# Mamba-2 chunks: the masked segment sums are made by TensorE instead of VectorE and TensorE

## The chip, the cores and the metric

The kernel runs on all 8 cores of one Trainium2 chip. Each core computes one prompt of 2048 tokens and 16 samples of one token; the cores exchange nothing. The metric is the device time of the slowest core in microseconds (us).

## The reference

Two layers run over each sequence. Layer 0 has two branches: A (a gated linear recurrence) and B (Mamba-2). The change touches branch B alone, and in it the chunked scan with 128 tokens a chunk, 16 heads of 64 channels in 2 groups of 8 heads:

```python
acs = jnp.cumsum(dtc * a_neg.reshape(G_B, hg), axis=2)
tri = jnp.tril(jnp.ones((qc, qc), bool))
seg = jnp.where(tri[:, :, None, None], acs[:, :, :, None] - acs[:, :, None], -jnp.inf)
cb = jnp.einsum('bctgn,bcsgn->bctsg', cc, bc)
wts = cb[..., None] * jnp.exp(seg) * dtc[:, :, None]
y_diag = jnp.einsum('bctsgh,bcsghp->bctghp', wts, xc)
a_last = acs[:, :, -1]
st = jnp.einsum('bcsgn,bcsgh,bcsghp->bcghpn', bc, jnp.exp(a_last[:, :, None] - acs) * dtc, xc)
# scan over chunks: s_start of each chunk, s <- exp(a_last) * s + st
y_off = jnp.einsum('bctgn,cbghpn,bctgh->bctghp', cc, s_start, jnp.exp(acs))
y = (y_diag + y_off).reshape(Bsz, lp, H_B, HD_B)[:, :L]
```

For a pair of tokens s <= t of a chunk and a head, `seg` is the sum of dt * a over the tokens after s up to t. For s > t the weight must be 0. Afterwards y gets a skip term, is multiplied by silu(z), normalised over each group and projected.

## The kernel before

Each core takes its 2048 prompt tokens in two passes (`ps` 0 and 1) of 1024, and each pass runs branch A, branch B, a seam (the rest of the output projection and the embedding gate), layer C (HGRN2), and a second seam. The samples ride along at some places.

Branch B of a pass has 8 chunks (`j`) times 2 groups (`g`). The code counts these 16 units with m = 2 j + g. For every unit the engines do, by the names of the code:

- TensorE: `xt` (5 transposes of x and B into PSUM, L963, and the scores B C^T, L964), `seg` (L971), `S` (the chunk's contribution to the state, L991), `yo` (from the running state, L1007), `yd` (8 heads, two products of 64 columns each, L1000 and L1001), `yt` (4 transposes, L1014), and for every even m `z` (the gate's projection for both groups, 16 products of 512 columns, L981).
- ScalarE: copies of `xt` to SBUF, `seg` (the exponential of the segment sums into `Ee`, L1536), `z` (silu), `sb` (the state in bf16), `sq` (squares and the root of the norm), `yt` (copy to `mixT`). Silu and the exponential need different activation tables, so there are two table loads for two units.
- VectorE: `rm` (the decay rows, L2005), `xd` (x times dt, twice), `w` (the score mask `cbm`, L2010, and the product on `Ee`, L2014), `s2` (state update, two steps), `y1` (two additions), `yz` (times silu(z)) and `yn` (norm).

The segment sums are made like this. VectorE multiplies the mask `mle` (1 where s' <= t) by dt * a of each head into `Rm`, 128 x 1024 in bf16. TensorE multiplies it by the mask `mgtB` (1 where s' > s), so that the sum over s' has the tokens after s up to t. That sum is exponentiated; where s > t it is 0, its exponential 1, and the mask in `cbm` removes it.

The order of all engines is written by hand. `b_order` makes one list for each engine: a step of unit m stands at m + its offset in `CHUNK_B`, and the lists are sorted by that number. Only the order on each engine follows from the numbers, no time. Among the units stand the steps of `OUT_B` and `ONCE_B`: `op` and `oa` (the eight blocks of the output projection of branch A's half, L909, and their additions to `hT`, L1954), `oq` and `ob` (four products of branch B's half for the first 512 tokens, L1034, and their additions, L1971), `dec` (three sums that only need dt, L931), `zs` (the samples' z), `dI` (diagonal matrices, L1987), `pt` and `hq`.

PSUM has 8 banks. `seg`, `z`, `op`, `oq`, `zs` and `pt` take turns on two pairs (group P), and each waits until the step two turns before has been read. `xt` has one bank (X), which VectorE's `w` empties. `S` and `yt` share one bank (T): `yt` waits until `s2` has read `S`, and the next `S` until ScalarE has copied `yt`. `xd` and `s2` wait for `xt`, `S` and `dec`; `yn` waits for `sq`.

The state is carried in `Sssm`; the weights come by DMA into a ring, and the first output block waits for `ab_w_out`.

Of the kernel before, what the change touches and what calls it, by code (L numbers as in the profile page):

```python
# [382 lines left out]
def write_program(counts):  # L383
# [5 lines left out]
    with ExitStack() as es:  # L389
# [333 lines left out]
        def tensor_program():  # L723
# [1047 lines left out]
        def vector_program():  # L1771
            V = nc.vector

            def setup():
# [4 lines left out]
                dve.wait_ge(*k_con.at("gt"))  # L1779
                V.tensor_copy(out=mgtB[:], in_=mgt[:]).then_inc(*d_con.up("mgtB"))  # L1780
# [813 lines left out]
```

## Time and profile before

| | us |
|---|---|
| median of 3 runs (1977.31 to 1989.73) | 1985.23 |
| the profiled execution | 1983.48 |
| its span, first to last instruction of the slowest core | 1982.1 |
| spans of the eight cores | 1960.5 to 1982.1 |
| TensorE busy | 1570.0 (79%) |
| VectorE busy | 1319.0 (67%) |
| ScalarE busy | 1160.2 (59%) |
| GpSimd busy | 320.4 (16%) |

The mean granted TensorE clock of the slowest core is 0.912 of full speed (2.4 GHz). The chain of work that ended last is 47% TensorE, 18% VectorE, 14% issue (time in which an engine waited for nothing that the profile shows), 8% ScalarE, 8% DMA.

The phases of branch B lie at about 209 to 388 us (pass 0) and 1155 to 1324 us (pass 1). The page's busy shares are averages over phases with different limits, so the phase of the change has to be read by itself. In the rows below, PE is TensorE, DVE is VectorE, ACT is ScalarE. A matmul's duration holds a tail that overlaps the next one; what a matmul costs in a row of them is the distance between two starts. A row "x16" merges 16 instructions. What ended the idle time ahead of a row stands in square brackets.

### The profile page before, as it was taken

What the parts mean: (1) busy time and instruction counts of PE and PEld (TensorE: products, weight loads), DVE (VectorE), ACT (ScalarE), POOL (GpSimd) and SP (SyncE); (2) the same over time, 40 slices, a digit from 0 to 9 for tenths busy, and PEclk for the clock granted to TensorE, in tenths of its full rate; (3) what the DMA queues carried; (4) which work ended last, traced back from release to release, by engine and by line L of the source; (5) the groups of instructions that cost most, each with busy time, mean ns of one, the idle gap of its engine ahead of it and who ended that gap; (6) DMA issues with size and microseconds to landing.
All of it is one profiled execution on the core that took longest, in us unless ns stands there. A gap on an engine that the chain in (4) does not pass through costs nothing.

```text
span 1982.1 us, 31535 instructions; the slowest of 8 cores (1960.5 to 1982.1 us)
## 1 busy us (share of the span) xinstructions
PE 1570.0 (79%) x10475; PEld 860.2 (43%) x10650; DVE 1319.0 (67%) x2000; ACT 1160.2 (59%) x1682; POOL 320.4 (16%) x265
## 2 busy tenths in 40 slices
PE   4899776776877798869689986677788788987587
PEld 4344343333544454444434433333455454554344
DVE  3566599743887866974545569964587776787645
ACT  3688456632765645653458855653476775577323
POOL 1000000000565554600000000000111101111000
PEclk9899887896999899879989998789998989998698
DMA  9032620245676576535602361033566556656422
GB/s 193 12 49 38 96 44 1 33 53 64 103 107 107 97 127 98 110 72 131 149 1 31 55 117 22 1 56 52 64 129 128 118 128 107 112 124 139 96 38 87
DMA packets 230866, 162.92 MB, mean 82 GB/s; under 512 B 8547, under 2 KB 222863, under 8 KB 230646
## 3 DMA queue, kind: packets, MB, share of 16 engines
q0 software_dynamic: 114448, 80.26, 30.9%
q1 hardware_dynamic: 116262, 80.66, 15.3%
q8 instruction: 89, 1.46, 0.3%
q14 instruction: 67, 0.55, 0.1%
HBM read 205.65 MB, written 35.82 MB: 122 GB/s over the span
## 4 chain that ended last, share of the span: by engine, by line
PE 47%; DVE 18%; issue 14%; ACT 8%; DMA 8%; POOL 4%; DVEq 1%; SPq 0%; ACTq 0%; another core or an unknown queue 0%; POOLq 0%
PE pb L739 16%; PE pb L1034 5%; PE pb L1077 5%; PE pb L909 5%; DMA s_S<-sbs 4%; PE pb L1206 3%; DMA wb<-ab_w_out 2%; PE pb L853 2%; DVE c_U L2254 2%; DVE c_B L2193 2%; PE pb L879 1%; ACT sq L1348 1%; PE pb L728 1%; DVE xnT L1820 1%; DMA bss<-s_S 1%
## 5 line engine op out<-in xcount | busy, mean ns | idle before, releaser
L739 PE MATMUL pb<-xnT,wb 128*128 128x512 bf16 x2364 | 563.9, 393 | 11.9 <-DVE hs_lm L2215 3.1
L739 PEld LDWEIGHTS pb<-xnT,wb 128*128 128x128 bf16 x2432 | 240.4, 101 | 304.1 <-issue 52.1
L1034 PE MATMUL pb<-mixT,wb 128*128 128x512 bf16 x499 | 125.2, 409 | 16.3 <-DVE mixT L2288 8.1
L909 PE MATMUL pb<-mixT,wb 128*128 128x512 bf16 x499 | 116.7, 390 | 19.3 <-DMA wb<-ab_w_out 13.4
L1206 PE MATMUL pb<-wb,xnT 128*128 128x256 bf16 x1024 | 124.7, 283 | 2.0 <-ACT rstd L1373 2.0
L1077 PE MATMUL pb<-xnT,wb 128*128 128x512 bf16 x499 | 123.5, 389 | 2.6 <-DVE hT L1971 1.6
L2336 POOL DMA_DIRECT2D wb<-c_w_in x64 | 57.8, 908 | 389.8 <-PE pb L728 185.6
L1206 PEld LDWEIGHTS pb<-wb,xnT 128*128 128x128 bf16 x1024 | 103.7, 102 | 22.5 <-issue 2.1
L2077 DVE TENSOR_TENSOR plesg<-plesg,pb 128x512 f32<-128x512 f32 x64 | 44.0, 687 | 91.5 <-ACT plesg L1601 86.8
L1601 ACT ACTIVATE plesg<-pb 128x512 f32<-128x512 f32 x64 | 38.1, 597 | 103.5 <-PE pb L1077 99.7
L2254 DVE SCALAR_TENSOR_TENSOR c_U<-c_U,c_sce,pb 128x128 f32<-128x128 f32 x224 | 77.7, 347 | 23.3
L1971 DVE TENSOR_TENSOR hT<-hT,pb 128x1024 f32<-128x1024 f32 x32 | 39.0, 1219 | 80.0 <-PE pb L1034 80.0
L2193 DVE TENSOR_TENSOR_SCAN c_B<-onesF,c_g 128x1024 f32<-128x1024 f32 x32 | 74.7, 2335 | 26.3 <-ACT c_g L1670 26.3
L1571 ACT CAST xnT<-hT 128x1024 bf16<-128x1024 f32 x32 | 33.4, 1045 | 98.1 <-DVE hT L1971 98.1
L1034 PEld LDWEIGHTS pb<-mixT,wb 128*128 128x128 bf16 x512 | 52.3, 104 | 84.9 <-issue 36.6
L909 PEld LDWEIGHTS pb<-mixT,wb 128*128 128x128 bf16 x512 | 50.1, 100 | 80.5 <-issue 27.3
L2336 POOL DMA_DIRECT2D wb<-ab_w_in x18 | 15.8, 886 | 414.5 <-PE pb L728 229.9
L1735 ACT ACTIVATE c_osq<-pb 128x1024 bf16<-128x1024 f32 x32 | 32.8, 1024 | 73.5 <-PE pb L1256 73.4
L1077 PEld LDWEIGHTS pb<-xnT,wb 128*128 128x128 bf16 x512 | 50.1, 99 | 58.4 <-issue 7.6
L1954 DVE TENSOR_TENSOR hT<-hT,pb 128x1024 f32<-128x1024 f32 x32 | 38.9, 1217 | 52.8 <-PE pb L909 52.8
L1685 ACT CAST vtm<-pb 128x1024 bf16<-128x1024 f32 x32 | 32.3, 1008 | 66.0 <-PE pb L1206 66.0
L981 PE MATMUL pb<-wb,xnT 128*128 128x512 bf16 x248 | 64.4, 414 | 7.1 <-DVE hT L1971 3.8
(338 smaller groups left out, 3500.3 us busy)
## 6 DMA issues: line engine op xcount, KB each, us to landing
wb<-c_w_in POOLq DMA_DIRECT2D x64, 512.0 KB, 10.4
wb<-ab_w_in POOLq DMA_DIRECT2D x18, 1024.0 KB, 12.6
hs_S<-sc SPq DMA_DIRECT2D x32, 512.0 KB, 5.8
cs<-hs_S SPq DMA_DIRECT2D x32, 512.0 KB, 3.8
xin<-xp SPq DMA_DIRECT2D x4, 2048.0 KB, 14.5
wb<-ab_w_out POOLq DMA_DIRECT2D x8, 1024.0 KB, 14.7
wb<-ple_gate POOLq DMA_DIRECT2D x8, 1024.0 KB, 9.4
s_S<-sbs SPq DMA_DIRECT2D x32, 256.0 KB, 4.6
```

Of the source, the lines that this page charges most:

```text
L739: i = T.matmul(pb[:, 512 * u:512 * u + 512], lhsT=wt[:, kc, fcol:fcol + 128], rhs=xnT[:, kc, 512 * u:512 * u + 512], start=kc == 0, stop=k ...
L853: i = T.matmul(pb[:, t0:t0 + 512], lhsT=dgB[s][:, kk, :], rhs=bx[s][:, t0 + kk:t0 + kk + 512], start=kk == 0, stop=kk == 3)
L909: i = T.matmul(pb[:, t0:t0 + 512], lhsT=w[:, k, (c % 4) * 128:(c % 4) * 128 + 128], rhs=mixT[:, slots[k], t0:t0 + 512], start=k == 0, stop ...
L981: i = T.matmul(pb[:, 512 * gg:512 * gg + 512], lhsT=xnT[:, kc, cs], rhs=wz[:, kc, :], start=kc == 0, stop=kc == 7)
L1034: i = T.matmul(pb[:, 512 * c:512 * c + 512], lhsT=w[:, k, f0:f0 + 128], rhs=mixT[:, slot(k), 512 * u:512 * u + 512], start=k == 0, stop=k ...
L1077: i = T.matmul(pb, lhsT=weight(key)[:, kc, (c % 4) * 128:(c % 4 + 1) * 128], rhs=xnT[:, kc, 512 * u:512 * u + 512], start=kc == 0, stop=kc ...
L1206: i = T.matmul(pb[:, j * 256:(j + 1) * 256], lhsT=xnT[:, kc, t0:t0 + 128], rhs=wv[:, kc, :], start=kc == 0, stop=kc == 7)
L1971: V.tensor_tensor(out=h2, in0=h2, in1=pb.rearrange("p (c t) -> p c t", t=512), op=ALU.add).then_inc(*d_out.up(name, ps, 1, c2, u))
L2077: V.tensor_tensor(out=plesg[c % 2][:], in0=plesg[c % 2][:], in1=pb, op=ALU.mult).then_inc(*d_ple.up(ps, layer, u, c, 0))
L2193: V.tensor_tensor_scan(out=c_B[s][:], data0=onesF[:, 0:1].to_broadcast([128, TH]), data1=c_g[s][:, 0:TH], initial=0.0, op0=ALU.mult, op1=A ...
L2254: V.scalar_tensor_tensor(out=c_U[:, j, :], in0=c_U[:, j - 1, :] if j else Sc[:, h, :], scalar=c_sce[s][:, j:j + 1], in1=pb[:, j * 128:(j + ...
L2336: G.dma_start(out=weight(key), in_=src).then_inc(*w_in[PLACES[done][0]].up(key))
```

## The change

TensorE now makes the whole segment sum, and the mask with it. Let a(s') be dt * a at token s'. The sum over s' <= t minus the sum over s' <= s is the wanted one. Per half unit (4 heads) TensorE accumulates in the same PSUM bank:

1. `mleB` as weights with `dtaN` (minus a, in bf16) as moving operand, each head's column repeated 128 times: minus the sum up to s. 512 columns.
2. For each of 4 heads, `dtaB` (a in bf16), one column repeated 128 times as weights, with `mleB` moving: the sum up to t. 128 columns each.
3. `identB` as weights with `never` moving, the same 128 x 128 table for each head: 0 where s <= t and -1e30 where not. 512 columns.

The exponential of that is 0 where s > t, so neither `Rm` nor `cbm` is made. `w` multiplies `Ee` directly by the scores in PSUM. Four small VectorE instructions once per pass (`dm`) make `mleB`, `never`, `dtaB`, `dtaN`. The step `seg` now waits for `dm` only. The offsets of the tables are new too.

```diff
 CHUNK_B = {
-    "pe": {"xt": -1.2473, "seg": -1.1874, "S": -0.2122, "yo": -0.0049, "yd": 0.0395, "yt": 2.2438},
...
+    "pe": {"seg": -1.0262, "xt": -0.8848, "S": 0.1364, "yd": 0.8621, "yo": 0.867, "yt": 2.8792},
...
 ONCE_B = {
...
-    "dve": {"dI": -0.9},
+    "dve": {"dm": -3.5571, "dI": -2.6387},
 }
...
                     elif st == "seg":
                         pb = bank.take_pair("P", "seg", ps, m)
                         pe.wait_ge(*bank.emptied(0))
                         pe.wait_ge(*bank.emptied(1))
-                        pe.wait_ge(*d_Rm.at(ps, m))
+                        pe.wait_ge(*d_dm.at(ps))
                         for q in range(2):
-                            i = T.matmul(pb[:, 512 * q:512 * q + 512], lhsT=mgtB[:], rhs=Rm[g][:, 4 * q:4 * q + 4, :].rearrange("p h t -> p (h t)"), start=True, stop=True)
+                            p4 = pb[:, 512 * q:512 * q + 512].rearrange("p (h t) -> p h t", t=128)
+                            T.matmul(p4, lhsT=mleB[:], rhs=dtaN[:, j, 8 * g + 4 * q:8 * g + 4 * q + 4].unsqueeze(2).to_broadcast([128, 4, 128]), start=True, stop=False)
+                            for h in range(4):
+                                hh = 8 * g + 4 * q + h
+                                T.matmul(p4[:, h, :], lhsT=dtaB[:, j, hh:hh + 1].to_broadcast([128, 128]), rhs=mleB[:], start=False, stop=False)
+                            i = T.matmul(p4, lhsT=identB[:], rhs=never[:].unsqueeze(1).to_broadcast([128, 4, 128]), start=False, stop=True)
                         i.then_inc(*p_seg.up(ps, m))
...
+                    if st == "dm":
+                        dve.wait_ge(*d_dt.at(ps, 1))
+                        V.tensor_copy(out=mleB[:], in_=mle[:]).then_inc(*d_dm.up(ps, "le"))
+                        V.tensor_scalar(out=never[:], in0=mle[:], scalar1=1e30, scalar2=-1e30, op0=ALU.mult, op1=ALU.add).then_inc(*d_dm.up(ps, "gt"))
+                        V.tensor_copy(out=dtaB[:], in_=dta[:]).then_inc(*d_dm.up(ps, "B"))
+                        V.tensor_scalar(out=dtaN[:], in0=dta[:], scalar1=-1.0, scalar2=None, op0=ALU.mult).then_inc(*d_dm.up(ps))
+                        continue
...
-                    if st == "rm":
-                        dve.wait_ge(*d_dt.at(ps, 1))
-                        if m > 1:
-                            dve.wait_ge(*p_seg.at(ps, m - 2))
-                        V.tensor_tensor(out=Rm[g][:], in0=mle[:].unsqueeze(1).to_broadcast([128, 8, 128]),
-                                        in1=dta[:, j, hs].unsqueeze(2).to_broadcast([128, 8, 128]), op=ALU.mult).then_inc(*d_Rm.up(ps, m))
-                    elif st == "w":
+                    if st == "w":
                         dve.wait_ge(*a_xt.at(ps, m, 1))
+                        dve.wait_ge(*a_seg.at(ps, m))
                         pb = bank.of("xt", ps, m)
-                        V.tensor_tensor(out=cbm[g][:], in0=pb[:, 320:448], in1=mle[:], op=ALU.mult).then_inc(*d_W.up(ps, m, "cb"))
+                        V.tensor_tensor(out=Ee[g][:], in0=Ee[g][:], in1=pb[:, 320:448].unsqueeze(1).to_broadcast([128, 8, 128]), op=ALU.mult).then_inc(*d_W.up(ps, m))
                         bank.empty(dve, "xt", ps, m)
-                        dve.wait_ge(*d_W.at(ps, m, "cb"))
-                        dve.wait_ge(*a_seg.at(ps, m))
-                        V.tensor_tensor(out=Ee[g][:], in0=Ee[g][:], in1=cbm[g][:].unsqueeze(1).to_broadcast([128, 8, 128]), op=ALU.mult).then_inc(*d_W.up(ps, m))
```

Behind the changed lines every line number moves by 6 or 7 (L1034 is L1041 now, L1971 is L1978).

The order of TensorE around the first `oq` of pass 0, before: yt(7), xt(11), S(10), seg(11), then `oq`(0) and yo(10).

```order
L1014 MATMUL pb<-identB,ynb_138 128x128 x4
L963 MATMUL pb<-identB,xbcT 128x128 x5
L964 MATMUL pb<-xbcT 128x128
L991 MATMUL pb<-xdt_123,btm_121 128x512
L971 MATMUL pb<-Rm_129,mgtB 128x512 x2
L1034 MATMUL pb<-mixT,wb 128x512 x16
L1007 MATMUL pb<-Sb_116,xbcT 128x512
```

The same engine and place now: yt(7), seg(11) in two halves, `oq`(0), xt(11), S(10), z(10).

```order
L1021 MATMUL pb<-identB,ynb_137 128x128 x4
L974 MATMUL pb<-dtaN,mleB 128x512
L977 MATMUL pb<-mleB,dtaB 128x128 x4
L978 MATMUL pb<-never,identB 128x512
L974 MATMUL pb<-dtaN,mleB 128x512
L977 MATMUL pb<-mleB,dtaB 128x128 x4
L978 MATMUL pb<-never,identB 128x512
L1041 MATMUL pb<-mixT,wb 128x512 x16
L965 MATMUL pb<-identB,xbcT 128x128 x5
L966 MATMUL pb<-xbcT 128x128
L998 MATMUL pb<-xdt_124,btm_122 128x512
L988 MATMUL pb<-wb,xnT 128x512 x16
```

So `seg` has moved ahead of `xt` and `S`, and it and `oq`(0) stand between `yt` and the next `xt`; z now stands ahead of the unit's yd and yo, where it stood behind them.

VectorE in the same part of pass 0, before: yn(8), Rm(12), yz(9), s2(10), xd(11), w(11) with its two rows, y1(10), and then `ob`(0).

```order
L2062 SCALAR_TENSOR_TENSOR ynb_126<-yy_125,ssq_127,wbn 128x512
L2005 TENSOR_TENSOR Rm_117<-mle,dta 128x1024
L2056 TENSOR_TENSOR yy_137<-yy_137,sz 128x512
L2031 TENSOR_TENSOR ytmp_124<-Sssm,eall 128x512
L2037 TENSOR_TENSOR Sssm<-ytmp_124,pb 128x512
L2022 TENSOR_TENSOR xdt_134<-xtm_132,dtt 128x512
L2025 TENSOR_TENSOR xdt_135<-xdt_134,eall 128x512
L2010 TENSOR_TENSOR cbm_131<-pb,mle 128x128
L2014 TENSOR_TENSOR Ee_130<-Ee_130,cbm_131 128x1024
L2043 TENSOR_TENSOR ytmp_124<-pb,eall 128x512
L2051 TENSOR_TENSOR yy_125<-ytmp_124,pb 128x512
L1971 TENSOR_TENSOR hT<-hT,pb 128x2x512
```

VectorE there now: yz(9), s2(10), xd(11), then `ob`(0) (L1978), w(11) in one row, y1(10) and yn(9).

```order
L2062 TENSOR_TENSOR yy_136<-yy_136,sz 128x512
L2037 TENSOR_TENSOR ytmp_125<-Sssm,eall 128x512
L2043 TENSOR_TENSOR Sssm<-ytmp_125,pb 128x512
L2028 TENSOR_TENSOR xdt_133<-xtm_131,dtt 128x512
L2031 TENSOR_TENSOR xdt_134<-xdt_133,eall 128x512
L1978 TENSOR_TENSOR hT<-hT,pb 128x2x512
L2019 TENSOR_TENSOR Ee_130<-Ee_130,pb 128x1024
L2049 TENSOR_TENSOR ytmp_125<-pb,eall 128x512
L2057 TENSOR_TENSOR yy_126<-ytmp_125,pb 128x512
L2068 SCALAR_TENSOR_TENSOR ynb_137<-yy_136,ssq_138,wbn 128x512
```

The rows of `Rm` and `cbm` are gone, and the first `ob` has moved from behind y1 to the place between xd and w.

## Rows read from the trace of the kernel before

**Rows 1.** Busy us (instructions) in four stretches; at the end PEclk, DMA share, GB/s

```profile
226.00:271.36 45.36, 42.94 (x359) 22.26 (x366) 34.68 (x58) 15.04 (x29) 1.75 (x2) 0.94 0.35 58
271.36:388.00 116.64, 77.65 (x558) 42.15 (x565) 103.04 (x147) 80.80 (x148) 1.57 (x2) 0.81 0.13 21
1165.08:1207.09 42.01, 37.83 (x235) 18.67 (x240) 34.33 (x56) 13.09 (x25) 1.75 (x2) 1.00 0.50 87
1207.09:1323.73 116.64, 76.51 (x551) 41.02 (x561) 103.04 (x147) 79.78 (x148) 1.57 (x2) 0.82 0.10 16
```

**Rows 2.** Timeline, VectorE, one unit: start us, us, engine, line

```profile
298.91 1.22 DVE L2005 TENSOR_TENSOR Rm<-mle,dta 128x1024 bf16<-128x1024 f32 x1
300.05 0.69 DVE L2056 TENSOR_TENSOR yy<-yy,sz 128x512 f32<-128x512 f32 x1
300.65 0.68 DVE L2031 TENSOR_TENSOR ytmp<-Sssm,eall 128x512 f32<-128x512 f32 x1
...
302.18 0.68 DVE L2022 TENSOR_TENSOR xdt<-xtm,dtt 128x512 bf16<-128x512 bf16 x1
...
303.58 0.28 DVE L2010 TENSOR_TENSOR cbm<-pb,mle 128x128 f32<-128x128 f32 x1
304.04 1.23 DVE L2014 TENSOR_TENSOR Ee<-Ee,cbm 128x1024 bf16<-128x1024 bf16 x1 [0.17 <-DVE cbm L2010]
305.18 0.68 DVE L2043 TENSOR_TENSOR ytmp<-pb,eall 128x512 f32<-128x512 f32 x1
...
307.37 1.22 DVE L2005 TENSOR_TENSOR Rm<-mle,dta 128x1024 bf16<-128x1024 f32 x1
```

**Rows 3.** Groups by line, 271.36 to 388 us: count, busy us, mean ns, idle

```profile
L2005 DVE TENSOR_TENSOR Rm<-mle,dta 128x1024 bf16<-128x1024 f32 x11 | 13.4, 1218 | 0.0
...
L1000 PEld LDWEIGHTS pb<-xtm,dI 128*128 128x128 bf16 x104 | 9.6, 117 | 4.2 <-issue 3.6
...
L2010 DVE TENSOR_TENSOR cbm<-pb,mle 128x128 f32<-128x128 f32 x12 | 3.4, 283 | 0.0
```

**Rows 4.** Timeline, pass 0: TensorE's and VectorE's first block, and `dI`

```profile
225.94 6.19 PE L909 MATMUL pb<-mixT,wb 128*128 128x512 bf16 x16 [9.55 <-DMA wb<-ab_w_out]
...
232.24 1.22 DVE L1954 TENSOR_TENSOR hT<-hT,pb 128x1024 f32<-128x1024 f32 x1 [16.63 <-PE pb L909]
233.38 2.68 DVE L1987 TENSOR_SCALAR dI<-identB,hb 128x128 bf16<-128x128 bf16 x16
```

**Rows 5.** Timeline, TensorE at full clock: xt, S, seg, yo, yd

```profile
265.18 0.44 PE L963 MATMUL pb<-identB,xbcT 128*128 128x128 bf16 x5
...
265.51 0.38 PE L991 MATMUL pb<-xdt,btm 128*128 128x512 bf16 x1
266.44 0.59 PE L971 MATMUL pb<-Rm,mgtB 128*128 128x512 bf16 x2 [0.55 <-DVE hT L1961]
266.87 0.38 PE L1007 MATMUL pb<-Sb,xbcT 128*128 128x512 bf16 x1
267.08 0.19 PE L1000 MATMUL pb<-xtm,dI 128*128 128x64 bf16 x1
267.11 0.19 PE L1001 MATMUL pb<-xdt,Ee 128*128 128x64 bf16 x1
```

**Rows 6.** Timeline, ScalarE: xt, the table load of seg, and sq behind it

```profile
308.09 0.60 ACT L1529 COPY xtm<-pb 128x512 bf16<-128x512 bf16 x1
...
308.95 1.28 ACT L1536 ACT_TABLE_LOAD   x1
...
311.16 0.62 ACT L1553 ACTIVATE ytmp<-yy 128x512 f32<-128x512 f32 x1
```

**Rows 7.** Timeline, TensorE: a z that starts at half clock

```profile
299.57 5.25 PE L981 MATMUL pb<-wb,xnT 128*128 128x512 bf16 x16
```

**Rows 8.** Timeline, TensorE: two f32 products of 128 columns

```profile
210.01 0.39 PE L931 MATMUL pb<-dta,mgt 128*128 128x128 f32 x2
210.24 0.39 PE L931 MATMUL pb<-dta,onesF 128*128 128x128 f32 x2
```

More of the change, by code:

```diff
@@ L291 @@
 CHUNK_B = {
[3 rows of a table removed]
[3 rows of a table added]
 }
-Z_B = {"pe": 0.10, "act": 0.101}
+Z_B = {"act": 0.1187, "pe": 0.2955}
 OUT_B = {
-    "pe": {"op": -1.5483, "oq": 9.9017},
-    "act": {"hq": 12.7397},
-    "dve": {"oa": -0.9614, "ob": 10.5205},
+    "pe": {"op": -0.4512, "oq": 10.0756},
+    "act": {"hq": 10.7801},
+    "dve": {"oa": -0.9565, "ob": 9.5574},
 }
 ONCE_B = {
-    "pe": {"dec": -6.0828, "zs0": 0.005, "zs1": 0.5752, "pt0": 13.0233, "pt1": 13.0427},
+    "pe": {"dec": -6.8083, "zs0": 0.2914, "zs1": 0.8913, "pt0": 13.094, "pt1": 13.8798},
     "act": {"dec": -1.999, "zs0": 0.301, "zs1": 0.311, "pt0": 13.001, "pt1": 13.301},
-    "dve": {"dI": -0.9},
+    "dve": {"dm": -3.5571, "dI": -2.6387},
 }
@@ L422, in write_program @@
         onesB = keep.take("onesB", [128, 128], BF16)
-        mgtB = keep.take("mgtB", [128, 128], BF16)
+        mleB = keep.take("mleB", [128, 128], BF16)
         dtt = keep.take("dtt", [128, NCH, 16])
@@ L493, in write_program @@
         sz = r.take("sz", [128, 2, 512])
-        Sb, Rm, Ee, cbm, xtm, btm, xdt, xdt2, ytmp, yy, ynb, ssq = ([] for _ in range(12))
+        never = r.take("never", [128, 128], BF16)
+        dtaB = r.take("dtaB", [128, NCH, 16], BF16)
+        dtaN = r.take("dtaN", [128, NCH, 16], BF16)
+        Sb, Ee, xtm, btm, xdt, xdt2, ytmp, yy, ynb, ssq = ([] for _ in range(10))
         for i in range(2):
             Sb.append(r.take(f"Sb{i}", [128, 512], BF16))
-            Rm.append(r.take(f"Rm{i}", [128, 8, 128], BF16))
             Ee.append(r.take(f"Ee{i}", [128, 8, 128], BF16))
-            cbm.append(r.take(f"cbm{i}", [128, 128]))
             xtm.append(r.take(f"xtm{i}", [128, 512], BF16))
@@ L658, in write_program @@
         d_dt, d_bxh, d_bdg, d_bcs = (signal(dve, n) for n in ("d_dt", "d_bxh", "d_bdg", "d_bcs"))
-        d_Rm, d_W, d_xdt, d_y1, d_S, d_yz, d_yn = (signal(dve, n) for n in ("d_Rm", "d_W", "d_xdt", "d_y1", "d_S", "d_yz", "d_yn"))
+        d_dm, d_W, d_xdt, d_y1, d_S, d_yz, d_yn = (signal(dve, n) for n in ("d_dm", "d_W", "d_xdt", "d_y1", "d_S", "d_yz", "d_yn"))
         d_smp = signal(dve, "d_smp")
@@ L929, in branch_b @@
                         pe.wait_ge(*d_dt.at(ps, 1))
+                        pe.wait_ge(*k_con.at("gt"))
                         for k, part in enumerate((mle, mgt, onesF)):
@@ L1778, in setup @@
                 V.tensor_copy(out=onesB[:], in_=onesF[:]).then_inc(*d_con.up("onesB"))
[L1779 to L1780 removed]
+                dve.wait_ge(*k_con.at("le"))
+                V.tensor_copy(out=mleB[:], in_=mle[:]).then_inc(*d_con.up("mleB"))
                 for s in range(2):
```

2 lines of the change are left out of this document (1 added, 1 removed), and 4 rows, old and new, of the table CHUNK_B.

## The prediction

> **What bounds the kernel now.** The change touches only branch B of layer 0, so I first located it. Each of the two passes has one such phase. I cut each in two at a VectorE row: a first part in which TensorE still has the eight output blocks to do (L909), and a second part with nothing but chunk units (one unit = one chunk and one of the two groups). The busy times of these four stretches [rows 1] say different things. In the first part TensorE is busy 42.9 of 45.4 us and 37.8 of 42.0: it sets the pace. In the second part, 116.64 us long in both passes to the hundredth, VectorE is busy 103 us, TensorE 78 and ScalarE 81. A length that repeats so exactly points to one engine that runs without waiting for the others.
>
> The timeline of VectorE confirms it [rows 2]. One unit, from one `Rm` to the next, lasts 298.91 to 307.37 = 8.46 us; each row starts where the row before lets it, and the only gaps are VectorE's waits for its own previous result. The second part is therefore a VectorE queue of 8.46 us a unit.
>
> **What is removed.** `Rm` costs 1.14 us of that queue (start of `Rm` 298.91 to start of the next row 300.05). `cbm` costs 0.46 us (303.58 to the start of `Ee` at 304.04, its own wait included) [rows 2]. The product on `Ee` stays: 304.04 to 305.18, 1.14 us. Its second operand now comes from PSUM; the row of `y1` at 305.18 (L2043) reads PSUM and costs as much per element as the SBUF ones, so I charge nothing. A unit becomes 8.46 - 1.14 - 0.46 = 6.86 us, made up of y1, yn, yz 2.79 (305.18 to 307.37, plus yz 0.60), s2 1.53, xd 1.40, w 1.14. The second part holds 11 `Rm` and 12 `cbm` [rows 3]: 11 x 1.14 + 12 x 0.46 = 18.1 us per pass, 36.1 in both, if VectorE stays the bound. The four small VectorE instructions of `dm` and the 16 of `dI` run while VectorE waits for weights, 16.63 us in pass 0 [rows 4]. They take 2.7 us for `dI` (L1987) [rows 4] and, at the price of small rows like `cbm` (0.28), about 1 us for `dm`; I cost them at nothing. Without that cover they would cost 3.7 us a pass.
>
> **What is added on TensorE.** Before, a unit's `seg` was 2 products of 512 columns, 0.43 us (266.44 to 266.87) [rows 5]. Now it is 2 x (512 + 4 x 128 + 512) = 3072 columns, three times as many: 1.28 us at 2.4 GHz, 2.56 at 1.2. Does that stay under 6.86 us? For a pair of units at full clock: z 16 x 0.216 = 3.45 (0.216 is half of today's seg); twice (xt 0.33 + S 0.22 + yo 0.22 + yd 16 x 0.03 = 0.46 + yt 0.22 + seg 1.28) = 5.5; sum 8.9 of 13.72 us. Room enough in sum.
>
> Now the order. After w(m) is done, TensorE does xt(m+1), S(m), z(m) for even m, yd(m), yo(m). It is through 0.1 + 0.33 + 0.22 + 3.45 + 0.46 + 0.22, with the last one's tail about 5.1 us after w(m); VectorE wants them at 6.86. Slack 1.7. For odd m they are long done. yt(m-2) then waits until VectorE has emptied the bank of S(m), which is done 2.79 + 1.53 = 4.32 us after w(m); seg follows it, ending at 6.7. ScalarE runs z (a table load of 1.28 and 0.92), yt (0.46), then seg with another table load (308.95 to 311.16) and xt (308.09 to 308.95 with its wait, 0.76 to 0.86) [rows 6]: z at 4.3 to 6.6, yt 7.1, seg 9.3, xt 10.1. VectorE wants xt at 6.86 + 4.32 = 11.18. Slack 1.1 us. So the chunk loop still runs at VectorE's pace. The new `w` waits for ScalarE's seg; that comes before xt, which xd ahead of it already waits for.
>
> **A rule against it.** The rows first: `yd` products on the full array, each with a weight load of its own, start 0.03 us apart (267.08, 267.11) [rows 5], while a load lasts 0.117 [rows 3]. The loads overlap the products here, and a seg with 12 of them takes the 1.28 above. The Trainium skill's page TensorE: Matmul & The Clock Gate (The mechanism, in its part on row and column tiling) says that weight loads overlap running products only where the row groups differ; by that rule the sum would be that of rival 2, 1958 us. The trace speaks against it.
>
> **The first part.** TensorE's list, by the same prices: seg(0) and xt(0) now come before the first output block, into the wait for its weights [rows 4]; seg(1) to seg(3) cost 0.85 more each; z(2) moves ahead of the last block, and VectorE's y1(2) behind it. Pass 1: 8 blocks at 3.45, three of (seg 1.28, xt 0.33, S 0.22), z 3.45, three of (yd, yo) 0.68 = 38.6 us from 1165.08, so y1(2) at about 1203.9 instead of 1207.09: 3.2 earlier. Pass 0 with 6.0 for its first, half-speed block and four sample products of 0.81: 44.4 us from 225.94 [rows 4], y1(2) at 270.6 instead of 271.36: 0.8 earlier. Bounds 4.0 us and, with hiccups like today's idle 2.4 and 4.2 us, -2; I take 2 us gain.
>
> **The half-output products.** `oq`(0) (L1034, now L1041) and `oq`(2) move. `oq`(0) stands between seg(11) and xt(11). It starts 0.1 + 0.22 + 1.28 = 1.6 us after the end of s2(9), which yt(7) ahead of it waits for, and ends at 5.05; xt(11) and S(10) follow, at 5.8. VectorE's s2(10) wants S(10) at 6.25 (xd, w, y1, yn, yz and its own first step), and `ob`(0), moved to behind xd(11), wants its product at 8.26. No stall. z(10) behind them is late, though: it ends at 9.1, and down ScalarE's queue (z 2.2, yt 0.46, seg 2.2, xt 0.86) xt(12) is there at 14.9, wanted at 14.85. I charge 0.5 us a pass, bounds 0 and 4 (a z or `oq` at half clock costs 3.4 more, and there is no slack here). `oq`(2) behind z(12) ends 7.7 us after w(12), yd(12) and yo(12) at 8.4; they are wanted at 9.1.
>
> **TensorE's clock.** In the second part it is granted 0.81 and 0.82 of full speed [rows 1]. Today's z takes up to 5.1 us where it starts at 1.2 GHz (299.57, 5.25 with its tail) [rows 7]. Against a slack of 1.1 only the worst cost 0.5; I take 2 us for both passes, bounds 0 and 30 (below).
>
> Sum: -36.1 - 2 + 1 + 2 = -35.1. The profiled execution took 1983.5 us, its span 1982.1 and 1.4 around it, and is 1.7 below the median 1985.2 of three. 1983.5 - 35.1 = 1948.4 us.
>
> **Rivals.**
> 1. The clock takes it. TensorE now has one idle gap of 2.8 us and one of 1 us per pair. If every z from 4 to 14 runs at 1.2 GHz (6.85 us), z ends at 7.9, ScalarE's z 10.1, yt 10.6, seg 12.9, xt 13.7: 2.5 us late per pair, 6 pairs, 2 passes = 30 instead of 2: 1976 us; half of them, 1962. For: today's 0.81. Against: TensorE will be busy 65% of the unit at full clock instead of 45%, and z starts behind little idle. Chance 0.15. The Trainium skill's page TensorE: Matmul & The Clock Gate (HAM oscillation) has the clock fall in kernels that leave gaps between bursts; by that rule this rival would be the case.
> 2. Weight loads exposed. If the 12 loads of a seg did not overlap, 12 x 0.1 = 1.2 us more each: hidden in the chunk loop by the slacks of 1.7 and 1.1, not in three segs of the first part (2 x 3.5) nor ahead of z(10) (2 x 1.2): 1948.4 + 9.4 = 1958 us. Chance 0.09.
> 3. Slower than before: TensorE streams an operand that repeats one element slowly. New operands have step 0 (`dtaN` as moving, `dtaB` as weights, `never` per head). No row shows one. The slowest products in the trace are the f32 ones, 0.23 us per 128 columns (210.01 to 210.24) [rows 8] against 0.055. If all but `never` ran like that, seg would take 2 x (0.92 + 0.92 + 0.22) = 4.1, a pair 3.45 + 2 x (1.45 + 4.1) = 14.6 and the first part 2 x 3 x 2.8 = 17 more; if `never` too, 5.5 us, a pair 17.4, over today's 16.9: +29 us in all, 2012. It decides from a seg of 5.3 us in the loop. Chance 0.07.
> 4. ScalarE's chain of z, yt, seg, xt becomes the bound, because each hand-over between engines costs more than the 0.1 us that I gave it (today's waits of VectorE for itself are 0.17 and 0.24). Eight hand-overs at 0.25 take the slack of 1.1 us and 0.1 more; at 0.4 they make each of 13 pairs 1.3 us late: 1948.4 + 17 = 1965 us. Chance 0.08.
>
> **How the numbers follow.** My sum 0.61, its own range 1942 to 1956: the first part's bounds (-2 and +4 us around zero, I took 2), the clock's 0 to 6, the run-to-run spread of the three runs. The rivals 0.15, 0.09, 0.07 and 0.08. Rivals 2 and 4 and the milder half of 1 lie below 1970; what is left above is 0.07 of rival 1 and rival 3, with some below 1940: range 1940 to 1970. A measurement here tells about 1% from no change. Faster by over 1% means below 1965.4: my case, rival 2, half of rivals 1 and 4, less 0.02 for what I have missed altogether: 0.61 + 0.09 + 0.075 + 0.04 - 0.02, about 0.79. Within 1%: 0.14. Slower: 0.07.
>
> **What would show it.** Right: VectorE's unit 6.9 us between equal rows in the chunk loop; `Ee` still 1.22 us; seg about 1.3 us at full clock; the second part about 99 us; granted clock there 0.85 or more; y1(2) 1 to 3 us earlier after the start of the first output block. Wrong: VectorE waiting for xt, yd or seg in each pair (rival 1), rows of L974 or L977 well over 0.22 and 0.055 us apart (rivals 2, 3).

## The result, and the profile after

| | before | after |
|---|---|---|
| median of the runs, us | 1984.16 (4 runs) | 1952.36 (4 runs) |
| ratio, 95% interval | | 0.9854 (0.9828 to 0.988) |
| profiled execution, us | 1983.48 | 1953.45 |
| its span, us | 1982.1 (core 0) | 1952.4 (core 3) |
| first part (first output block to y1(2)), pass 0 / pass 1, us | 45.42 / 42.01 | 44.71 / 39.79 |
| second part, pass 0 / pass 1, us | 116.64 / 116.64 | 101.28 / 102.59 |

The change is worth 31.8 us between the medians. 1948.4 us was forecast with a range of 1940 to 1970, and 1952.36 was measured. All medians and ratios here and below leave out executions that were disturbed on one die.

The same four stretches of the changed kernel as [rows 1] show of the one before (busy us of TensorE, its weight loads, VectorE, ScalarE and GpSimd, then the granted clock, the DMA share and GB/s):

```profile
229.28:273.99 44.71, 44.71 (x385) 23.69 (x386) 25.89 (x32) 13.93 (x26) 1.02 (x2) 0.95 0.31 53
273.99:375.27 101.28, 79.08 (x687) 46.13 (x685) 87.40 (x123) 77.89 (x145) 2.31 (x3) 0.91 0.17 27
1149.72:1189.51 39.79, 39.60 (x262) 20.12 (x263) 27.70 (x34) 14.51 (x28) 1.58 (x2) 1.00 0.33 61
1189.51:1292.10 102.59, 79.14 (x684) 45.27 (x681) 87.49 (x124) 77.88 (x145) 1.74 (x3) 0.92 0.17 27
```

The first part runs from the first output block to the y1 step of unit 2, the second from there to the last run of output products behind the loop. The second part is 15.4 and 14.1 us shorter, and its two lengths no longer agree: VectorE now waits for others somewhere. TensorE is busy for as long as before (79 us against 78) although a `seg` has three times the columns, since its granted clock rose from 0.81 to 0.91.

One unit on VectorE in the changed kernel (timeline; the last row begins the next unit), to be laid beside [rows 2]:

```profile
300.36 1.21 DVE L2019 TENSOR_TENSOR Ee<-Ee,pb 128x1024 bf16<-128x1024 bf16 x1
301.49 0.68 DVE L2049 TENSOR_TENSOR ytmp<-pb,eall 128x512 f32<-128x512 f32 x1
302.42 0.69 DVE L2057 TENSOR_TENSOR yy<-ytmp,pb 128x512 f32<-128x512 f32 x1 [0.24 <-DVE ytmp L2049]
303.02 0.74 DVE L2068 SCALAR_TENSOR_TENSOR ynb<-yy,ssq,wbn 128x512 bf16<-128x512 f32 x1
303.68 0.68 DVE L2062 TENSOR_TENSOR yy<-yy,sz 128x512 f32<-128x512 f32 x1
304.29 0.68 DVE L2037 TENSOR_TENSOR ytmp<-Sssm,eall 128x512 f32<-128x512 f32 x1
305.21 0.69 DVE L2043 TENSOR_TENSOR Sssm<-ytmp,pb 128x512 f32<-128x512 f32 x1 [0.24 <-DVE ytmp L2037]
305.81 0.69 DVE L2028 TENSOR_TENSOR xdt<-xtm,dtt 128x512 bf16<-128x512 bf16 x1
306.61 0.69 DVE L2031 TENSOR_TENSOR xdt<-xdt,eall 128x512 bf16<-128x512 bf16 x1
307.21 1.21 DVE L2019 TENSOR_TENSOR Ee<-Ee,pb 128x1024 bf16<-128x1024 bf16 x1
```

From 300.36 to 307.21 are 6.85 us. Most units of the loop repeat this to 0.01 us. `Ee` with its second operand in PSUM still takes 1.21.

TensorE's `seg` in the unit before and in this one:

```profile
292.44 0.58 PE L1021 MATMUL pb<-identB,ynb 128*128 128x128 bf16 x4 [2.06 <-DVE Sssm L2043]
292.82 0.63 PE L974 MATMUL pb<-dtaN,mleB 128*128 128x512 bf16 x1
293.25 0.63 PE L977 MATMUL pb<-mleB,dtaB 128*128 128x128 bf16 x4
...
295.32 0.44 PE L965 MATMUL pb<-identB,xbcT 128*128 128x128 bf16 x5
...
300.23 0.38 PE L974 MATMUL pb<-dtaN,mleB 128*128 128x512 bf16 x1
300.45 0.39 PE L977 MATMUL pb<-mleB,dtaB 128*128 128x128 bf16 x4
300.67 0.38 PE L978 MATMUL pb<-never,identB 128*128 128x512 bf16 x1
```

Behind z the products of 512 columns start 0.22 us apart, which is 2.4 GHz, whichever operand repeats its elements, and the four of 128 columns with four weight loads take 0.22 together too. In every second unit TensorE has first waited for VectorE, nearly always 2.06 us. In three of the four such units of pass 0 the same `seg` then starts its rows 0.43 us apart, 1.2 GHz: 2.50 us from 292.82 to 295.32. The first of the four, at 278.88, still runs at 2.4 GHz.

### The profile page after: what moved, and what is told of

Its sections match the earlier page's. It is cut to its first block, busy times and chain, and to the rows that moved or that the text cites. A ratio compares the mean times of both kernels' runs of the same rounds, so it can differ in the third digit from the quotient of the medians.

```text
span 1952.4 us, 32145 instructions; the slowest of 8 cores (1927.7 to 1952.4 us)
## 1 busy us (share of the span) xinstructions
PE 1602.3 (82%) x10970; PEld 877.4 (45%) x10970; DVE 1275.4 (65%) x1944; ACT 1159.9 (59%) x1682; POOL 322.6 (17%) x265
## 3 DMA queue, kind: packets, MB, share of 16 engines
q1 hardware_dynamic: 116262, 80.66, 15.4%
## 4 chain that ended last, share of the span: by engine, by line
PE 54%; DVE 14%; issue 10%; ACT 9%; DMA 8%; POOL 4%; SPq 1%; DVEq 0%; ACTq 0%; POOLq 0%
PE pb L740 16%; PE pb L1041 6%; PE pb L910 6%; PE pb L1084 5%; DMA s_S<-sbs 3%; PE pb L1213 3%; PE pb L988 2%; PE pb L854 2%; DVE c_U L2260 2%; PE pb L880 1%; DVE c_B L2199 1%; PE pb L729 1%; ACT sq L1355 1%; DMA wb<-ab_w_out 1%; PE pb L768 1%
## 5 line engine op out<-in xcount | busy, mean ns | idle before, releaser
L740 PE MATMUL pb<-xnT,wb 128*128 128x512 bf16 x2432 | 575.7, 393 | 6.5 <-DVE hs_lm L2221 2.3
L1041 PE MATMUL pb<-mixT,wb 128*128 128x512 bf16 x512 | 124.3, 404 | 17.5 <-DVE mixT L2294 8.1
L1084 PE MATMUL pb<-xnT,wb 128*128 128x512 bf16 x512 | 125.2, 389 | 1.6 <-DVE hT L1978 1.6
L1978 DVE TENSOR_TENSOR hT<-hT,pb 128x1024 f32<-128x1024 f32 x32 | 39.1, 1221 | 81.8 <-PE pb L1041 81.8
L1041 PEld LDWEIGHTS pb<-mixT,wb 128*128 128x128 bf16 x512 | 51.9, 103 | 86.0 <-issue 35.7
L768 PE MATMUL pb<-sq,onesB 128*128 128x512 bf16 x64 | 29.5, 467 | 57.7 <-ACT sq L1355 57.5
L1692 ACT CAST vtm<-pb 128x1024 bf16<-128x1024 f32 x32 | 32.3, 1008 | 65.0 <-PE pb L1213 65.0
```

What stands on the lines that cost most here:

```text
L740: i = T.matmul(pb[:, 512 * u:512 * u + 512], lhsT=wt[:, kc, fcol:fcol + 128], rhs=xnT[:, kc, 512 * u:512 * u + 512], start=kc == 0, stop=k ...
L768: T.matmul(pb[:, :], lhsT=onesB[:], rhs=sq[:, c % 4, :], start=c == 0, stop=c == 7).then_inc(*p_nrm.up(ps, w, u, c))
L1041: i = T.matmul(pb[:, 512 * c:512 * c + 512], lhsT=w[:, k, f0:f0 + 128], rhs=mixT[:, slot(k), 512 * u:512 * u + 512], start=k == 0, stop=k ...
L1084: i = T.matmul(pb, lhsT=weight(key)[:, kc, (c % 4) * 128:(c % 4 + 1) * 128], rhs=xnT[:, kc, 512 * u:512 * u + 512], start=kc == 0, stop=kc ...
L1978: V.tensor_tensor(out=h2, in0=h2, in1=pb.rearrange("p (c t) -> p c t", t=512), op=ALU.add).then_inc(*d_out.up(name, ps, 1, c2, u))
```

## Where VectorE waits now

VectorE waits for other engines for 2.9 us of the second part in pass 0 and 4.0 in pass 1 (before: nothing). One more wait, 1.63 us for `ssq` at the end of the loop, is there before and after alike and is left out here and below. Most of the rest lies in the units with a half-output product `oq`. The longest wait of pass 0, on TensorE and on VectorE:

```profile
319.87 0.58 PE L1021 MATMUL pb<-identB,ynb 128*128 128x128 bf16 x4 [2.06 <-DVE Sssm L2043]
320.25 0.63 PE L974 MATMUL pb<-dtaN,mleB 128*128 128x512 bf16 x1
...
322.69 3.62 PE L1041 MATMUL pb<-mixT,wb 128*128 128x512 bf16 x16
326.14 0.44 PE L965 MATMUL pb<-identB,xbcT 128*128 128x128 bf16 x5
...
326.48 0.38 PE L998 MATMUL pb<-xdt,btm 128*128 128x512 bf16 x1
```

```profile
324.85 0.69 DVE L2037 TENSOR_TENSOR ytmp<-Sssm,eall 128x512 f32<-128x512 f32 x1
326.96 0.69 DVE L2043 TENSOR_TENSOR Sssm<-ytmp,pb 128x512 f32<-128x512 f32 x1 [1.42 <-PE pb L998]
```

seg(11) falls into one of the units at 1.2 GHz and takes 2.44 us (320.25 to 322.69), and `yt` ahead of it 0.38 instead of 0.22. `oq`(0) behind it ends at 326.14, and S(10) comes 1.42 us too late for s2(10); the slow clock makes 1.28 of that. In pass 1 the same wait is 1.82 us, with the slow stretch a little later. TensorE's rows there:

```profile
1236.12 0.38 PE L1021 MATMUL pb<-identB,ynb 128*128 128x128 bf16 x4 [2.06 <-DVE Sssm L2043]
1236.34 0.38 PE L974 MATMUL pb<-dtaN,mleB 128*128 128x512 bf16 x1
...
1237.52 0.63 PE L978 MATMUL pb<-never,identB 128*128 128x512 bf16 x1
1237.95 5.00 PE L1041 MATMUL pb<-mixT,wb 128*128 128x512 bf16 x16
1242.79 0.44 PE L965 MATMUL pb<-identB,xbcT 128*128 128x128 bf16 x5
```

seg(11) begins at full clock here; the clock falls at its end, and `oq`(0) takes 4.84 us (1237.95 to 1242.79) where 3.45 is its price at full clock. Five of the seven waits of 2.06 us in the two loops are followed by a stretch at 1.2 GHz. The other waits are 0.35 to 0.70 us each: xd for ScalarE's copy of xt, and two `ob` for their `oq`.

## Experiments

The theory after the result: (a) VectorE's queue bounds the chunk loop before and after; (b) the 2.2 and 3.5 us by which the second parts are longer than the forecast of 99.1 come from where `oq` stands; (c) the new order of the tables is of little weight by itself. Rivals: TensorE or ScalarE already bounds the unit; the order made the gain.

**Products alone, order alone.** `e1_old_order` keeps the new products and goes back to the old tables. Beside the two lines below, the offsets of ScalarE, VectorE and the output steps are those of before as well.

```diff
-    "pe": {"seg": -1.0262, "xt": -0.8848, "S": 0.1364, "yd": 0.8621, "yo": 0.867, "yt": 2.8792},
+    "pe": {"xt": -1.2473, "seg": -1.1874, "S": -0.2122, "yo": -0.0049, "yd": 0.0395, "yt": 2.2438},
-Z_B = {"act": 0.1187, "pe": 0.2955}
+Z_B = {"pe": 0.10, "act": 0.101}
```

> The changed kernel's operations in the order of the kernel before: all six tables that set the order are those of before, without the entry for Rm and with dm ahead of dI. Theory (VectorE's queue sets the unit; the new order only helps to fill it): VectorE's unit in the loop stays near 6.9 us, at most 7.2 where z (3.6 us) stands ahead of the next xt; dI (2.7 us) now lies among the first output blocks and may cost up to 2.7 a pass. The time is 1952 to 1968 us, 1958 as a middle. Rival (the order made most of the gain): 1975 us or more, with idle VectorE in every unit.

`e2_new_order` is the other half: the kernel before with the new tables.

```diff
-    "dve": {"rm": -2.3142, "xd": -0.705, "w": -0.6811, "s2": 0.2842, "y1": 0.4701, "yz": 0.9714, "yn": 1.6031},
+    "dve": {"rm": -2.53, "xd": -1.452, "w": -1.3805, "s2": -0.4588, "y1": 0.2797, "yz": 0.4919, "yn": 1.4561},
```

> The kernel before (Rm, its exponential and the score mask all there) with the order of the changed kernel, Rm put where before had it, at the end of a unit. Theory: VectorE's unit is 8.46 us again and the second part about 116 us; what the order can give is the 1 to 3 us of the first part of each pass, so 1978 to 1985 us. Rival (the order made the gain): below 1965 us.

| | median, us | ratio to the kernel before | second parts, us |
|---|---|---|---|
| before | 1984.16 | 1 | 116.64, 116.64 |
| changed kernel | 1952.36 | 0.9854 (0.9828 to 0.988) | 101.28, 102.59 |
| e1, products alone | 2000.34 | 1.0082 (1.0047 to 1.0116) | 118.66, 123.68 |
| e2, order alone | 1982.30 | 0.9984 (0.9949 to 1.0018) | 116.71, 116.69 |

e2 came as expected. e1 came as its rival had said: without the new order the change makes the kernel slower. VectorE has its 18 us less to do, and waits that long or longer. Two of its rows in e1, and three of TensorE (timeline):

```profile
308.93 0.69 DVE L2062 TENSOR_TENSOR yy<-yy,sz 128x512 f32<-128x512 f32 x1 [1.49 <-ACT sz L1550]
313.78 1.22 DVE L2019 TENSOR_TENSOR Ee<-Ee,pb 128x1024 bf16<-128x1024 bf16 x1 [1.23 <-ACT Ee L1543]
```

```profile
298.54 0.63 PE L965 MATMUL pb<-identB,xbcT 128*128 128x128 bf16 x5 [2.96 <-DVE Ee L2019]
...
302.75 3.62 PE L988 MATMUL pb<-wb,xnT 128*128 128x512 bf16 x16
...
309.59 0.38 PE L998 MATMUL pb<-xdt,btm 128*128 128x512 bf16 x1 [2.67 <-ACT mixT L1572]
```

VectorE's waits sum to 18.9 us in pass 0 and 24.2 in pass 1 of that kernel. In the old order TensorE makes xt, S, seg, yo, yd and z one behind the other. xt must wait until `w` has emptied its one PSUM bank (2.96 us at 298.54), and z at the end of that row starts only at 302.75, too late for `sz`. In the next unit S waits 2.67 us until ScalarE has copied yt out of the bank that the two share; seg stands behind it, and its exponential `Ee` comes too late. So (c) falls, and two runs ask which entry matters.

The second parts of e1 are 9.1 us longer than those of the kernel before; its span is 17.3 us longer (1999.4 against 1982.1). The other 8 us lie outside these phases and stay unexplained.

**One entry of the order at a time.** `e7_seg_behind` puts only `seg` back behind `xt` and `S`:

```diff
-    "pe": {"seg": -1.0262,
+    "pe": {"seg": -0.86,
```

> The changed kernel with one entry of TensorE's order changed: seg(m) behind xt(m) and S(m-1), as in the kernel before, instead of ahead of them. xt(m) must wait until w(m-1) has emptied its bank. Theory (this place made the kernel with the old order slow): seg, its exponential and the copy of xt now begin only after w(m-1), 3.7 to 6.3 us ahead of xd(m), which is wanted 4.4 us after it; so VectorE waits 1 to 2 us in every second unit, 12 to 24 us in all, 1964 to 1976 us. Rival (seg's place does not matter, z's does): below 1957 us.

`e8_z_behind` puts only z back behind yd and yo:

```diff
-Z_B = {"act": 0.1187, "pe": 0.2955}
+Z_B = {"act": 0.1187, "pe": 0.871}
```

> The changed kernel with the other entry of TensorE's order changed: z(m) behind yd(m) and yo(m), as in the kernel before, instead of ahead of them. Theory (z was late with the old order only because xt, S and seg ahead of it waited for w): z ends 0.7 us later, at 4.4 us after S, and its exponential function sz is ready about 2 us before yz wants it, so nothing changes, 1949 to 1956 us. Rival (z's place is what the new order gains by): VectorE waits 1 to 1.5 us for sz in every second unit, 1965 us or more.

e7 took 2024.63 us, ratio 1.022 (1.0185 to 1.0254): 72 us over the changed kernel, where 12 to 24 had been expected. Its second parts last 140.89 and 137.40 us, and VectorE's waits there sum to 41.5 and 38.0 us, which is nearly the whole of the loss. One unit of it (TensorE, ScalarE, VectorE):

```profile
305.07 0.64 PE L965 MATMUL pb<-identB,xbcT 128*128 128x128 bf16 x5 [4.09 <-DVE Ee L2019]
...
306.04 0.63 PE L974 MATMUL pb<-dtaN,mleB 128*128 128x512 bf16 x1
...
308.90 1.02 ACT L1543 ACTIVATE Ee<-pb 128x1024 bf16<-128x1024 f32 x1 [4.34 <-PE pb L978]
309.82 0.58 ACT L1536 COPY xtm<-pb 128x512 bf16<-128x512 bf16 x1
...
310.51 0.69 DVE L2028 TENSOR_TENSOR xdt<-xtm,dtt 128x512 bf16<-128x512 bf16 x1 [1.26 <-ACT xtm L1536]
```

TensorE waits 4.09 us for `w` with seg behind it, then runs seg at 1.2 GHz; ScalarE waits for seg ahead of the copy of xt that VectorE wants, 1.26 us late. That is the mechanism as expected. The next unit shows the other one, which the expectation lacked though e1 has it too:

```profile
315.62 0.38 PE L998 MATMUL pb<-xdt,btm 128*128 128x512 bf16 x1 [1.85 <-ACT mixT L1572]
315.83 0.38 PE L974 MATMUL pb<-dtaN,mleB 128*128 128x512 bf16 x1
```

```profile
320.34 0.69 DVE L2028 TENSOR_TENSOR xdt<-xtm,dtt 128x512 bf16<-128x512 bf16 x1 [2.85 <-ACT xtm L1536]
```

S shares its PSUM bank with yt, and behind a z ScalarE has a table load and `sz` to do before it copies yt out. With seg behind S, seg waits for that too, and VectorE then 2.85 us for xt. So it waits 0.9 to 3.5 us for xt in nearly every unit, not 1 to 2 in every second one. More than half of all the waiting lies in the units with `oq`, the longest of which lasts 19.07 us from y1 to y1; its waits were not followed one by one.

e8 took 1965.25 us, ratio 0.9926 (0.9891 to 0.9962). The rival had said 1965 or more, with VectorE waiting 1 to 1.5 us for `sz`, and it was right, if only just in the time. The rows of TensorE and VectorE:

```profile
298.83 0.38 PE L998 MATMUL pb<-xdt,btm 128*128 128x512 bf16 x1
300.02 0.19 PE L1007 MATMUL pb<-xtm,dI 128*128 128x64 bf16 x1 [0.81 <-DVE yy L2057]
...
300.70 0.58 PE L988 MATMUL pb<-wb,xnT 128*128 128x512 bf16 x1
```

```profile
308.58 0.69 DVE L2062 TENSOR_TENSOR yy<-yy,sz 128x512 f32<-128x512 f32 x1 [1.18 <-ACT sz L1550]
```

yd, too, has one bank. It stands idle until VectorE's `yy` of the unit before has emptied it, so z behind it starts 1.87 us after S (298.83 to 300.70), not 0.9 as I had reckoned. In the changed kernel z starts 0.21 us after S and fills that wait. In the same units VectorE then waits 0.99 us more for the copy of xt. The second parts are 112.81 and 111.25 us long, 20.2 longer together, and the first parts 5.4 shorter, since z(2) now stands behind their end.

**VectorE with more and with less to do.** `e3_extra_dve` gives VectorE back a product of the size of `Rm`, written to a tile `Xm` of its own:

```diff
+                    if st == "s2":
+                        V.tensor_tensor(out=Xm[:], in0=mle[:].unsqueeze(1).to_broadcast([128, 8, 128]),
+                                        in1=dta[:, j, hs].unsqueeze(2).to_broadcast([128, 8, 128]), op=ALU.mult).then_inc(*d_con.up("Xm", ps, m))
```

> The changed kernel with one more product of 128x1024 on VectorE in each unit, ahead of s2, the same operands and size as the Rm that the change removed, into a tile that nobody reads; TensorE's new work stays. Theory: each unit is longer by the whole 1.14 us, 8.0 us, since nothing else bounds it; some 13 units a pass, two passes, less about 3 us of waits that it fills: 26 to 30 us more, 1978 to 1983 us. Rival (VectorE now has slack that it would fill, and ScalarE's chain or the clock bounds the unit): less than 15 us more, below 1967 us.

It took 1977.07 us, 24.7 us over the changed kernel. By the ratios, 0.995 (0.9906 to 0.9994) against 0.9854, it is about 19. Either way it is somewhat less than the 26 to 30 expected and more than the rival's 15. The added row lasts 1.13 us to the start of the next, and from `Ee` to `Ee` are 7.99 us:

```profile
292.19 1.21 DVE L2023 TENSOR_TENSOR Ee<-Ee,pb 128x1024 bf16<-128x1024 bf16 x1
...
296.12 1.22 DVE L2017 TENSOR_TENSOR Xm<-mle,dta 128x1024 bf16<-128x1024 f32 x1
297.25 0.69 DVE L2041 TENSOR_TENSOR ytmp<-Sssm,eall 128x512 f32<-128x512 f32 x1
...
300.18 1.22 DVE L2023 TENSOR_TENSOR Ee<-Ee,pb 128x1024 bf16<-128x1024 bf16 x1
```

So the 6.86 us of a unit are VectorE's queue: what it is given back it costs in full, 1.14 us a unit for a row of 1.13. In the total some of it fills waits: the one for S(10) shrank from 1.42 to 0.94 us and from 1.82 to 1.16, and the others are all but gone. The second parts last 114.38 and 114.23 us, 24.7 longer together.

`e5_w_one_head` takes 1.0 us away from it:

```diff
-                        V.tensor_tensor(out=Ee[g][:], in0=Ee[g][:], in1=pb[:, 320:448].unsqueeze(1).to_broadcast([128, 8, 128]), op=ALU.mult)
+                        V.tensor_tensor(out=Ee[g][:, 0:1, :], in0=Ee[g][:, 0:1, :], in1=pb[:, 320:448].unsqueeze(1), op=ALU.mult)
```

> The changed kernel with w (VectorE's product of the decay with the scores, 128x1024) made for one head of eight only; the scores of the other seven are left out of the result. VectorE loses about 1.0 us a unit. It asks what stands behind VectorE. Theory: with 5.8 us of VectorE a unit, ScalarE's chain (z, yt, seg, xt) and TensorE's half clock, which now leave 1.1 to 1.7 us free, begin to show: the unit falls to about 6.0 us, 20 to 26 us less in all, about 1930 us. Rival 4 of the prediction (another engine already bounds the unit of 6.86 us): less than 8 us faster than the changed kernel, 1945 us or more.

It has a single execution to go by: 1950.6 us, and second parts of 96.12 and 97.60 us. The units mostly alternate between 5.92 and 6.32 us, but the waits grew to 8.5 us in pass 0 and 10.0 in pass 1 (0.3 to 0.5 for the copy of xt in every second unit, 1.7 and 2.2 for S(10), 2.6 and 1.3 for two `ob` of pass 0). The unit fell nearly as expected (5.9 to 6.3 against about 6.0), so it was VectorE's queue that had set it. The total did not; it meets the figure of the rival (1945 or more), though the units speak against the rival's reason. 11.6 us of the gain were paid out again as waits, and two other stretches of this one execution were longer, the one between the two phases by 5.6 us and the first part of pass 1 by 2.3. Why stays open.

**TensorE with more to do.** `e4_seg_twice` makes the products of seg twice:

```diff
-                        for q in range(2):
+                        for q in (0, 1, 0, 1):
```

> The changed kernel with the products of seg made twice (6144 columns, about 2.6 us a unit at full clock, into the same banks, which start anew, so that the numbers are the same). Theory: in the loop TensorE has room for it (8.9 us of 13.72 a pair, now 11.5), VectorE's unit stays 6.86 us; it costs 1.3 us for each of three seg in the first part and about 1.3 where oq(0) stands between seg(11) and xt(11), so 8 to 12 us in all, 1960 to 1965 us, and the granted clock of the second part rises above 0.93. Rival (TensorE's work, its clock or the chain from seg to the exponential bounds the unit): at least half of 1.3 us on each of 32 units, 1973 us or more.

It took 1970.91 us, ratio 0.995 (0.9928 to 0.9971): 19 us over the changed kernel, between the two expectations. The first parts grew by 3.4 and 3.6 us. In the second (108.64 and 109.83 us, granted clock 0.95 and 0.93) four of seven units of pass 0 ahead of the first `oq` stay at 6.85 from y1 to y1, and where z and the second table load fall together VectorE waits:

```profile
307.68 1.28 ACT L1543 ACT_TABLE_LOAD   x1 [0.79 <-PE pb L978]
...
309.89 0.58 ACT L1536 COPY xtm<-pb 128x512 bf16<-128x512 bf16 x1
```

```profile
310.57 0.69 DVE L2028 TENSOR_TENSOR xdt<-xtm,dtt 128x512 bf16<-128x512 bf16 x1 [1.28 <-ACT xtm L1536]
```

The chain of rival 4 (z, yt, seg and xt on ScalarE) is the next bound, then, and it is near: 1.3 us more of seg per unit reach it. One seg, as the change has it, reaches it once in the two loops ahead of `oq`, behind a slow z (0.51 us in pass 1).

**Another place for `oq`.** `e6_oq_later` is a version that should beat both:

```diff
-    "pe": {"op": -0.4512, "oq": 10.0756},
-    "act": {"hq": 10.7801},
-    "dve": {"oa": -0.9565, "ob": 9.5574},
+    "pe": {"op": -0.4512, "oq": (11.2756, 13.6756, 15.0, 15.87)},
+    "act": {"hq": (11.9801, 14.3801, 17.0, 17.5)},
+    "dve": {"oa": -0.9565, "ob": (10.7574, 13.1574, 15.495, 17.0)},
...
-        out += [(at + 0.40 * c, st, c) for c in range(8)] if st in ("op", "oa") else [(at + 1.20 * c, st, c) for c in range(4)]
+        out += [(at + 0.40 * c, st, c) for c in range(8)] if st in ("op", "oa") else [(at[c], st, c) for c in range(4)]
```

> The changed kernel with the four products oq of a pass (3.5 us of TensorE each) at other places: not ahead of xt(11) and S(10), but behind S(11), behind S(13), ahead of S(15) and behind yo(15), where TensorE waits at the end of the loop; ob and hq follow them. Theory (VectorE's 1.4 and 1.8 us of waiting for S(10), and 0.4 to 0.7 us for each of the others, come from where oq stands): VectorE does not wait for S(10), two of the four additions ob (1.15 us each) move into its idle time at the end, second part 97 to 99 us instead of 101.3 and 102.6, 1944 to 1948 us. Rival (the waits come from seg at half clock and only move on): 1950 to 1954 us.

It took 1943.34 us (5 runs), ratio 0.9813 (0.9786 to 0.9839). That interval and the one of the changed kernel overlap a little, but the slowest of the five (1947.39) is faster than the fastest of the changed kernel (1949.41). Its second parts (windows, the columns as above):

```profile
271.54:369.95 98.41, 78.52 (x687) 45.20 (x685) 87.50 (x123) 77.64 (x145) 2.30 (x3) 0.95 0.18 28
1183.38:1281.41 98.03, 78.16 (x684) 45.10 (x682) 87.32 (x124) 77.37 (x145) 1.74 (x3) 0.95 0.18 28
```

They are 2.9 and 4.6 us shorter, 7.4 in all, of the 9.0 between the medians. The wait for S(10) is gone, and VectorE's waits fell from 2.9 and 4.0 us to 1.5 and 1.1. That settles (b) for the waits at `oq`: they did not move on. It makes 1.4 and 2.9 us of the gain. The rest has another source: two of the four additions `ob` now lie at the end of the loop, where VectorE had been idle (365.13 and 368.41 in pass 0). So the lengths just under 99.1 us are not a proof of that forecast by themselves.

## Why the prediction was right, and where it was not

- **What bounds the kernel; what is removed.** Right. The unit was forecast at 6.86 us and is 6.86 in most of the loop; e3 shows from the other side that VectorE's queue sets it. The PSUM operand of `w` costs nothing extra (1.21 us). The four rows of `dm` and the 16 of `dI` lie in the wait for weights as they were costed: VectorE begins them at 216.37, TensorE's first block starts at 229.28.
- **What is added on TensorE.** seg at full clock takes 1.32 us (1.28 forecast). Rival 3 is out: `dtaN`, `dtaB` and `never` stream like any operand. Rival 2 is out: four loads of 128x128 within 0.22 us of products do not lengthen them. The Trainium skill's page TensorE: Matmul & The Clock Gate (The mechanism) says in one place that loads overlap running products only where the row groups differ; for these full-array products that does not hold, and the measurement decides. In another place the same section also lets a load into the background weight buffer go ahead, which fits the rows.
- **The order.** The sum was right that the new order leaves VectorE's pace free (slacks of 1.7 and 1.1 us); e4 shows them used up by one more seg, not by this one. What the prediction left unsaid is that the products are worth nothing without the order: with the old one the change costs 16 us (e1) instead of bringing 32. The order alone brings nothing clear either (e2, 0.9984); the gain needs both.
- **The half-output products.** This step missed. "No stall" for s2(10) rested on S(10) at 5.8 us against 6.25 wanted, with seg(11) at 1.28 us and `oq`(0) at 3.45. They stand behind TensorE's wait of 2.06 us; seg(11) took 2.44 in pass 0, `oq`(0) 4.84 in pass 1. The step said that there is no slack if z or `oq` run at half clock, and priced that as a bound only; it did not see that the wait ahead of them makes it the frequent case (five of seven), for seg too. The term was 0.5 us a pass; the second parts came out 101.28 - 99.1 = 2.2 and 102.59 - 99.1 = 3.5 us longer than the forecast (116.64 - 18.06 + 0.5 = 99.1). In pass 1 0.8 of that is the slow z of the next step. e6 takes the waits at `oq` away.
- **TensorE's clock.** The direction was right: 0.91 and 0.92 granted, after 0.81 and 0.82 [rows 1], against the 0.85 or more that was named. In pass 0 every z takes 3.62 us with its tail, none the 5.25 of [rows 7]; in pass 1 one takes 4.4 and makes two units 0.8 us longer together. 2 us were charged for both passes; the clock's main cost lies in the step above. Rival 1 is out: outside the units with `oq` the slow clock costs VectorE 0.8 us and not 30. TensorE: Matmul & The Clock Gate (HAM oscillation) in the Trainium skill has the clock fall with gaps between bursts. The trace agrees with that for most of the seg behind 2.06 us of waiting, but the page's own case is a longer wait for data, so it did not speak for rival 1 as plainly as the prediction had it.
- **The first part.** Forecast 44.4 and 38.6 us from the first block to y1(2); measured 44.71 and 39.79. Together 2.9 us shorter than before, 2 charged.
- **Rival 4.** Not the bound here, but e4 and e5 both meet it next: VectorE waits there for ScalarE's copy of xt.
- **The sum.** On the two spans: first parts -2.9, second parts -29.4, sum -32.3 against -35.1. The 2 us charged for the clock, of which 0.8 showed ahead of `oq`, covered part of what `oq` cost more, and the first parts gained 0.9 more than charged; that the total is only 4 us off owes something to this luck. The span fell by 29.7; the 2.6 between lie outside the changed phases (+3.3 to the first block of pass 0, -2.6 between the branches, +1.9 behind the second). They compare core 0 with core 3, and no run here tells noise from cause in them.

## What to carry to other kernels

When an engine's queue sets the pace with no wait in it, work that is taken off it comes back in full as long as the others stay ahead, until the next wait: look for that wait by adding work to each other engine. Work that moves to another engine has to be placed as well: an instruction that waits for a single PSUM bank holds up all that stands behind it, so put what is ready (here z and seg) ahead of it. And a long product that is only needed at the end belongs into the idle time at the end of the loop, not into a chain with 0.5 us to spare; price every step of such a chain at half clock if an idle stretch comes ahead of it.

## What was not expected

The clock follows the order as well as the amount of work. The same `seg` takes 1.32 us behind z and mostly 2.50 behind 2.06 us of waiting in pass 0, and where seg still gets full clock after such a wait, the product behind it may not. With three times the columns in seg the granted clock of the second part went from 0.81 to 0.91, and with six times to 0.95 and 0.93 (e4). With the work of the changed kernel and fewer waits it was 0.95 (e6), and behind long waits 0.81 and 0.82 (e7).

That the changed kernel's operations in the old order are 16 us slower than the kernel that the change set out from (e1), and one moved entry 72 us slower than the changed kernel (e7), was not expected either.
